# Two transformer blocks on one core: four modulation tiles leave the second layer's attention, and the overflow flags are read sooner

## The chip, the core and the metric

One core of a Trainium2 chip runs the whole program in one launch. Its engines work side by side and meet at semaphores: TensorE (PE) multiplies matrices into eight PSUM banks B[0] to B[7], VectorE (DVE) and ScalarE (ACT) read the banks and write SBUF, GpSimd (POOL) does small work, and SyncE (SP) issues nearly all transfers from HBM. The metric is device time in microseconds (us), lower is better; a kernel's time is the median of its runs.

## What is computed

The input is a sequence of 256 tokens of width 1024. It goes through two layers of a first block (an even and an odd one) and one layer of a second block. The change lies in the odd layer. Cut to that, the reference is:

```python
def first_block(x, c, ...):
    cs = jax.nn.silu(c)
    for l in range(DEPTH):                                   # DEPTH = 2
        mod = (cs @ ada_w[l] + ada_b[l])[:, None, :]         # 1024 x 6144
        sh1, sc1, g1, sh2, sc2, g2 = jnp.split(mod, 6, axis=-1)
        h = rms_norm(x, norm1_g[l]) * (1.0 + sc1) + sh1
        y = even_mixer(h, ...) if l % 2 == 0 else odd_mixer(h, ...)
        x = x + g1 * y
        h = rms_norm(x, norm2_g[l]) * (1.0 + sc2) + sh2
        x = x + g2 * hier_moe(h, ...)                        # 16 experts, 2 chosen per token
    return rms_norm(x, final_g)

def odd_mixer(h, w_in, w_out, cmp_pos, cmp_w1, cmp_b1, cmp_w2, cmp_b2, cos, sin):
    p = h @ w_in                                             # 1024 x 2608
    ...
    k_cmp = compress_blocks(kc, ...)                         # 15 blocks of 32 tokens, 2-layer network
    v_cmp = compress_blocks(vc, ...)
    o = nsa_attention(q, k_cmp, v_cmp, ks, vs, kw, vw, gates)  # compressed + selected + windowed
    return merge_heads(o) @ w_out
```

The vectors sh, sc and g come from the condition c alone. So the product `cs @ ada_w[l]` depends on no token, and its parts may be computed at any time before they are used.

## The kernel before

**Tiles and the ring.** Nearly all weights come through `ring`, six SBUF slots of 2 MB. `PHASES` lists the weight tiles in the order in which they are loaded and used; tile n goes to slot (n + 1) mod 6. SP issues the load of tile n when tile n - 6 has been used (`slot_free` waits on the one counter `tile_used`), and PE waits for a tile's landing with `landed_tile`. So the list fixes the order of the loads and of their uses together.

**Modulation.** The modulation vectors are made in ten groups, G = 0 to 9. A group has four tiles of 1024 x 512 weights (two in the last two groups). `mod_tile(G, k)` multiplies tile k: eight row chunks of 128 rows, four products of 128 x 128 each, 32 products in all, into 128 columns of a raw bank, B[2] for G = 4. Each product is fp32 and stands in the trace as two instructions, so that a tile is 64 and a chunk is 8. `mod_out(G)` on ACT copies the raw bank to SBUF (`mod_raw(G)`), `mod_turn(G)` turns it with four transposes on PE into B[3], and `mod_columns(G)` on DVE adds the bias and raises `mod_ready`. Group 4 makes g1 and sh2 of the second layer, group 5 makes sc2 and g2.

**The order of the work around the change** is written out by hand, engine by engine. On PE it runs: `small_experts("moe0")` (the first expert stage, which ends with `down(3, 1)` and `scatter(3)`); `moe_rest_pe`, a fallback for more than 64 tokens on one expert that is skipped by a branch on a flag that DVE has computed (`overflows`); a wait for `moe_added`, DVE's last addition to x; the transposes of the normalised tokens (`token_transposes("h2", ...)`), which ACT and DVE write to hT with scale and shift; `fast_project("odin", ...)`, the projection by a seven-product scheme, five tiles, whose sums of weights and rows DVE makes first; the compressed branch (hidden layer of the compressor, then transposes `qkv_group(8)` to `qkv_group(11)`, then 64 small products of queries and compressed keys, which raise `cscore_ready`); and `attention("att1")`.

**Attention of the odd layer.** `attention("att1")` walks 24 items in groups of three: selected scores, windowed scores, compressed values. At step t PE makes the scores of item t, then its share of modulation chunks, then the value product of item t - 3, then the transposes of item t - 2. `MOD_WORK` says which group the shares belong to and over how many steps each group's 32 chunks are spread: `"att1": (4, (12, 12))` is group 4 over steps 0 to 11 and group 5 over steps 12 to 23, 2 or 3 chunks a step. DVE takes the row maxima of the scores (L1477) and scales the probabilities; ACT takes the exponentials (L1014); both copy the turned probabilities to PT (L592).

## Time and profile before

| | |
|---|---|
| Time, median of 3 runs | 1316.29 us (1316.22 to 1320.61) |
| The profiled execution | 1314.97 us, of which the span is 1312.9 us |
| PE busy | 1211.2 us (92%) |
| DVE busy | 496.1 us (38%) |
| ACT busy | 275.1 us (21%) |
| Mean granted TensorE clock | 0.97 of full |
| Modulation tiles (L2349) | 2304 instructions, 85.6 us busy |
| DMA | 357.46 MB, 272 GB/s over the span |

The places that the change touches, on the profile's time axis: the first expert stage's last product ends at 330.3 us; the transposes of h2 start at 335.3; the projection runs to 409.7, the compressed branch from 410.4 to 430.4, the odd attention from 430.5 to 507.

How to read it: a busy share is a mean over stages with different limits, so a change in one stage is priced from that stage's own rows. The profiled execution is one run, 0.1% below the median. A granted clock of 1.00 is 2.4 GHz for TensorE and 0.50 is 1.2 GHz.

### The profile page before, as it was taken

Reading aid. Unit: us, or ns where it says so; the run is one execution under the profiler, and the core shown is the slowest. Engines: PE = TensorE matmul, PEld = TensorE weight load, DVE = VectorE, ACT = ScalarE, POOL = GpSimd, SP = SyncE. Lnnn points to the kernel's source line nnn. Section 1 sums busy time; section 2 is a strip of 40 time slices with the busy share of each in tenths; the row PEclk is TensorE's granted clock in tenths of the full one; section 3 lists DMA queues with packets and bytes.
Section 4 is the critical chain, followed back from the end, with each engine's and each line's share of the span. In section 5 each row is a group of like instructions: output and inputs, shape, how many; then the busy total and the mean of one; then the engine's idle time right before and its main releaser. Section 6 shows DMA issues by size and latency. Waiting matters only on the chain.

```text
span 1312.9 us, 18617 instructions
## 1 busy us (share of the span) xinstructions
PE 1211.2 (92%) x7752; PEld 702.3 (53%) x7752; DVE 496.1 (38%) x1210; ACT 275.1 (21%) x651; POOL 113.8 (9%) x202
## 2 busy tenths in 40 slices
PE   4899989999799899899987999999999699999996
PEld 4788655434687665643446845655544443332333
DVE  1655542113764773411153643331132640201134
ACT  0113421212112462211122121113320211020110
POOL 2110010000111000100000000000000222122121
PEclk8999999999899899899998999999999799999999
DMA  9977949999946563599996333294325489999993
GB/s 354 386 215 244 386 149 356 387 387 387 338 137 218 200 227 138 197 383 387 387 386 243 136 128 122 73 388 143 105 100 209 174 315 409 393 387 397 386 386 148
DMA packets 173805, 357.46 MB, mean 272 GB/s; under 512 B 15845, under 2 KB 20502, under 8 KB 173718
## 3 DMA queue, kind: packets, MB, share of 16 engines
q1 hardware_dynamic: 171710, 353.14, 73.6%
q10 hardware_dynamic: 2008, 3.07, 0.7%
q8 instruction: 66, 1.08, 0.3%
q14 instruction: 21, 0.17, 0.0%
HBM read 355.14 MB, written 1.05 MB: 271 GB/s over the span
## 4 chain that ended last, share of the span: by engine, by line
PE 60%; DVE 5%; DMA 5%; ACT 3%; issue 1%; SPq 0%; POOL 0%; DVEq 0%; ACTq 0%
PE bank L2775 9%; PE bank L2285 7%; PE bank L3071 4%; PE bank L2424 4%; PE bank L2302 4%; PE bank L2549 4%; DMA ring<-in_w_down 3%; PE bank L3131 3%; PE bank L2349 2%; PE bank L2851 2%; PE bank L2598 2%; DMA ring<-in_moe_w_down 1%; PE bank L2519 1%; PE bank L2717 1%; PE bank L2416 1%
## 5 line engine op out<-in xcount | busy, mean ns | idle before, releaser
L2775 PE MATMUL bank<-ring,A 128*64 128x512 f32 x512 | 115.2, 597 | 1.7 <-DVE pb L1884 1.7
L2549 PE MATMUL bank<-ring,A 128*64 128x512 f32 x512 | 116.0, 598 | 0.0
L2285 PE MATMUL bank<-ring,OT 128*128 128x512 f32 x224 | 97.2, 593 | 1.3 <-ACT OT L1292 0.8
L2349 PE MATMUL bank<-ring,cact 128*32 128x128 f32 x2304 | 85.6, 305 | 9.9 <-DMA ring<-in_ada_w 7.5
L841 POOL TENSOR_TENSOR rstd<-rstd,nhalf 128x1 f32<-128x1 f32 x20 | 15.7, 787 | 796.6 <-DVE rstd L1416 796.5
L2349 PEld LDWEIGHTS bank<-ring,cact 128*32 128x32 f32 x2304 | 70.7, 123 | 24.0 <-issue 15.6
L2775 PEld LDWEIGHTS bank<-ring,A 128*64 128x64 f32 x512 | 34.8, 136 | 71.7 <-issue 70.8
L2285 PEld LDWEIGHTS bank<-ring,OT 128*128 128x128 f32 x224 | 42.2, 190 | 53.5 <-issue 52.5
L2549 PEld LDWEIGHTS bank<-ring,A 128*64 128x64 f32 x512 | 34.3, 136 | 65.3 <-issue 64.2
L2302 PE MATMUL bank<-ring,hT 128*128 128x256 f32 x264 | 62.6, 392 | 2.3 <-ACT hT L966 2.3
L2598 PE MATMUL bank<-ring,pb 128*64 128x512 f32 x256 | 57.7, 597 | 0.2
L2302 PEld LDWEIGHTS bank<-ring,hT 128*128 128x128 f32 x264 | 51.7, 198 | 9.8 <-issue 2.5
L2424 PE MATMUL bank<-ring,hT 128*128 128x512 f32 x128 | 55.8, 594 | 0.0
L3071 PE MATMUL bank<-hT,ring 128*128 128x256 f32 x256 | 55.8, 380 | 0.0
L3071 PEld LDWEIGHTS bank<-hT,ring 128*128 128x128 f32 x256 | 48.5, 190 | 6.7 <-issue 0.2
L2302 PE MATMUL bank<-gate,A 128*128 128x256 f32 x176 | 40.0, 380 | 3.0 <-DVE A L1363 3.0
L3131 PE MATMUL bank<-ring,hT 128*128 128x512 f32 x96 | 42.6, 593 | 0.0
L2262 PE MATMUL bank<-ident,pb 128*128 128x128 f32 x128 | 21.7, 332 | 20.5 <-DVE pb L1424 14.9
L2424 PEld LDWEIGHTS bank<-ring,hT 128*128 128x128 f32 x128 | 24.2, 190 | 29.1 <-issue 29.0
L966 ACT ACTIVATE hT<-bank,modc 128x128 f32<-128x128 f32 x48 | 17.9, 459 | 95.2 <-PE bank L2262 93.9
L592 DVE COPY PT<-bank 128x384 f32<-128x384 f32 (+1 forms) x34 | 17.7, 522 | 53.2 <-PE bank L2441 50.9
L2302 PEld LDWEIGHTS bank<-gate,A 128*128 128x128 f32 x176 | 33.3, 190 | 8.2 <-DVE A L1363 3.8
(503 smaller groups left out, 1895.4 us busy)
## 6 DMA issues: line engine op xcount, KB each, us to landing
ring<-in_ada_w SPq DMA_DIRECT2D x24, 2048.0 KB, 9.3
ring<-in_moe_w_gate SPq DMA_DIRECT2D x32, 1024.0 KB, 12.3
ring<-in_moe_w_up SPq DMA_DIRECT2D x32, 1024.0 KB, 14.2
ring<-in_moe_w_down SPq DMA_DIRECT2D x16, 2048.0 KB, 19.8
ring<-in_w_gate SPq DMA_DIRECT2D x16, 2048.0 KB, 11.2
ring<-in_w_up SPq DMA_DIRECT2D x16, 2048.0 KB, 11.2
ring<-in_w_down SPq DMA_DIRECT2D x16, 2048.0 KB, 20.4
ring<-in_w_in SPq DMA_DIRECT2D x13, 2048.0 KB, 19.6
```

Source lines behind the costliest of these rows:

```text
L966: ins = a.activation(hT[:, c, rows], bank[:, i * P:(i + 1) * P], ACT.Identity, bias=modc[:, shift, c:c + 1], scale=modc[:, scale, c:c + 1])
L2262: ins = nc.tensor.transpose(trans_bank(k)[:, i * P:(i + 1) * P], src[:, tt, c0:c0 + P], ident[:])
L2285: ins = mm(B[2 * (m % 2) + tt][:], lhs[:, c, tt * P:(tt + 1) * P], w[:, c, :], start=c == 0, stop=c == C - 1)
L2302: ins = mm(bank[:, 0:256], lhs[i], rhs[:, i, :], start=i == 0 and not more, stop=i == 3, skip_group_check=more)
L2349: ins = mm(B[MOD_RAW_BANK[G]][32 * q:32 * (q + 1), k * P:(k + 1) * P], cact[:, c0 + c:c0 + c + 1].broadcast_to([P, 32]), w[:, c, q * P:(q ...
L2424: ins = mm(B[2 + tt][:], hT[:, c, tt * P:(tt + 1) * P], w[:, c, :], start=c == 0, stop=c == C - 1)
L2549: ins = mm(B[b][64 * odd:64 * (odd + 1), :], wide_h[c][:, slot:slot + 64], w[:, 2 * pair + odd, :, r, :], start=c == 0, stop=c == C - 1)
L2598: ins = mm(B[r][64 * b:64 * (b + 1), :], hidT_small[half][k][:, slot:slot + 64], w[:, 2 * r + b, :], start=k == 0, stop=k == 1)
L2775: ins = mm(B[b][64 * odd:64 * (odd + 1), :], wide_h[c][:, slot:slot + 64], w[:, 2 * pair + odd, r, :], start=c == 0, stop=c == C - 1)
L2851: ins = mm(B[r][64 * b:64 * (b + 1), :], hidT_wide[half][k][:, slot:slot + 64], w[:, 2 * r + b, :], start=k == 0, stop=k == 3)
L3071: ins = mm(B[2 * (m % 2) + a // 2][:, (a % 2) * T:(a % 2 + 1) * T], w[:, c, a * P:(a + 1) * P], hT[:, c, :], start=c == 0, stop=c == C - 1)
L3131: ins = mm(B[4 + u % 2][:], hT[:, c, (u % 2) * P:(u % 2 + 1) * P], w[:, c, :], start=c == 0, stop=c == C - 1)
```

## The change

Group 4 leaves the attention. Its first two tiles are used right behind the first expert stage, ahead of the wait for `moe_added`, into B[1]; ACT copies their half to PT, and PE waits for that copy before the second projection tile writes B[1]. The third tile stands between `qkv_group(9)` and `qkv_group(10)`, the fourth behind the products of the compressed values; both go to B[2], and ACT copies their half behind the compressed keys. The turn is done behind the 64 score products, and `mod_columns(4)` on DVE behind the compressed softmax in step 0 of the attention. Group 5 is spread over steps 0 to 19 in place of 12 to 23. On the loads' side, two of the eight tiles now stand ahead of the five projection tiles. In both small expert stages PE reads the overflow flag ahead of `down(3, 1)` and not behind `scatter(3)`; in the last stage the place of the read stays.

```diff
-          ("odin", 5), ("cmp", 2), ("mod_c", 8), ("odout", 2), ...
+          ("mod_c", 2), ("odin", 5), ("cmp", 2), ("mod_c_rest", 6), ("odout", 2), ...
...
 def mod_tile_of(G, k):
+    if G == 4 and k >= 2:
+        return TILE["mod_c_rest"] + k - 2
     return MOD_TILE[G] + k
...
     def mod_raw(G):
+        if G == 4:
+            return PT_flat[:, 256:768]
...
-    MOD_WORK = {"att0": (1, (4, 4)), "att1": (4, (12, 12)), "att2": None}
+    MOD_WORK = {"att0": (1, (4, 4)), "att1": (5, (20,)), "att2": None}
...
@@ block.sync
+        columns(p["ada_w"][1], TILE["mod_c"], 2048, 2)
         columns(p["od_w_in"][0], TILE["odin"], 0, 5)
...
-        columns(p["ada_w"][1], TILE["mod_c"], 2048, 8)
+        columns(p["ada_w"][1], TILE["mod_c_rest"], 2048 + 1024, 6)
...
@@ block.scalar
         trans_out("h2", modulated(1, 0))
+        tile_ready(act, mod_tile_of(4, 1))
+        a.copy(mod_raw(4)[:, 0:256], B[1][:, 0:256]).then_inc(s["mod_half_out"], 1)
...
         a.activation(kcmpT[:], B[6][:, 0:60], ACT.Identity, bias=b2k[:, 0:1]).then_inc(s["act_once"], 1)
+        tile_ready(act, mod_tile_of(4, 3))
+        a.copy(mod_raw(4)[:, 256:512], B[2][:, 256:512]).then_inc(s["mod_raw_out"], 1)
...
@@ block.vector
-        attention("att1", compressed_softmax)
+        def beside_first():
+            compressed_softmax()
+            mod_columns(4)
+        attention("att1", beside_first)
...
@@ block.tensor, fast_project
+                if (name, j) == ("odin", 1):
+                    pe.wait_ge(s["mod_half_out"], 1)
                 product(B[j % 2], a11, b11).then_inc(s["fast_product"], 1)
...
@@ small_experts
             for q in range(1, 4):
                 down(q, 0)
                 scatter(q - 1)
+                if q == 3:
+                    over = overflows(pe, name)
                 down(q, 1)
             scatter(3)
-            moe_rest_pe(name)
-        def moe_rest_pe(name):
+            moe_rest_pe(name, over)
+        def moe_rest_pe(name, over):
...
-            over = overflows(pe, name)
             with pe.If(over > 0):
...
+                if not large:
+                    pe.wait_ge(s["moe_added"], i + 1)
...
         small_experts("moe0")
+        for k in range(2):
+            mod_tile(4, k)
         pe.wait_ge(s["moe_added"], 1)
...
-        for g in range(8, 12):
+        for g in range(8, 10):
+            qkv_group(g)
+        mod_tile(4, 2)
+        for g in range(10, 12):
             qkv_group(g)
...
         ins.then_inc(s["vcmp_ready"], 1)
+        mod_tile(4, 3)
         pe.wait_ge(s["act_once"], ACT_ONCE["kcmp_out"])
...
         ins.then_inc(s["cscore_ready"], 1)
+        mod_turn(4)
         pe.wait_ge(s["cscore_out"], 1)
         attention("att1")
```

The same on PE's own list of instructions, at three places. The first is the end of the first expert stage. Before, the read of the flag (TENSOR_LOAD and two register instructions) stands behind the last products of `scatter(3)`, right ahead of the branch over the fallback:

```order
L2618 MATMUL bank<-A_parts,pb_parts 128x512
L2618 MATMUL bank<-OT_parts,pb_parts 128x512
L2618 MATMUL bank<-A_parts,pb_parts 128x512
L604 TENSOR_LOAD flag [waits flag_ready]
L604 ISA x2
L2665 COMPARE_AND_BRANCH
```

Now it stands behind `scatter(2)`, and the second half of the last expert weights, `down(3, 1)`, is queued behind it:

```order
L2634 MATMUL bank<-OT_parts,pb_parts 128x512
L2634 MATMUL bank<-A_parts,pb_parts 128x512
L608 TENSOR_LOAD flag [waits flag_ready]
L608 ISA x2
L2614 MATMUL bank<-ring,pb 64x512 [waits landed0]
L2614 MATMUL bank<-ring,pb 64x512 x7
```

Behind the fallback (its last rows are the products with `zeros` and a branch that are skipped) PE's list before goes on with the transposes of h2, which wait for DVE's x:

```order
L2681 COMPARE_AND_BRANCH
L2700 MATMUL bank<-ident,zeros 128x512 x4
L2665 UNCONDITIONAL_BRANCH
L2262 MATMUL bank<-ident,pb 128x128 [waits tr_act,xn_ready,moe_added]
L2262 MATMUL bank<-ident,pb 128x128 x3
```

Now the two modulation tiles (rows with `cact`) stand ahead of them and wait only for their own landing; the wait for `moe_added` that appears at the branch lies inside the skipped part:

```order
L2717 MATMUL bank<-ident,zeros 128x512 x4
L2682 UNCONDITIONAL_BRANCH [waits moe_added]
L2365 MATMUL bank<-ring,cact 32x128 [waits landed1,mod_raw_out]
L2365 MATMUL bank<-ring,cact 32x128 x31
L2365 MATMUL bank<-ring,cact 32x128 [waits landed2]
L2365 MATMUL bank<-ring,cact 32x128 x31
L2276 MATMUL bank<-ident,pb 128x128 [waits tr_act,xn_ready,moe_added]
L2276 MATMUL bank<-ident,pb 128x128 x3
```

The second place is the end of the compressed branch on PE. Before, the products of the compressed keys and values (`w2c`) are followed by the score products (`kcmpT`) and by the first scores of the attention (`A`):

```order
L3028 MATMUL bank<-OT,w2c 128x60 [waits tr_act,tr_dve]
L3028 MATMUL bank<-OT,w2c 128x60
L3033 MATMUL bank<-w2c,OT 15x64 x8
L3043 MATMUL bank<-kcmpT,A 128x15 [waits vcmp_out,act_once]
L3043 MATMUL bank<-kcmpT,A 128x15 x31
L2392 MATMUL bank<-A 128x128 [waits max_ready,cscore_out]
```

Now the fourth tile stands between values and score products, and the turn (`PT`) between these and the first scores:

```order
L3052 MATMUL bank<-OT,w2c 128x60 [waits tr_act,tr_dve]
L3052 MATMUL bank<-OT,w2c 128x60
L3057 MATMUL bank<-w2c,OT 15x64 x8
L2365 MATMUL bank<-ring,cact 32x128 [waits landed5]
L2365 MATMUL bank<-ring,cact 32x128 x31
L3068 MATMUL bank<-kcmpT,A 128x15 [waits vcmp_out,act_once]
L3068 MATMUL bank<-kcmpT,A 128x15 x31
L2377 MATMUL bank<-ident,PT 128x128 [waits mod_ready,mod_raw_out]
L2377 MATMUL bank<-ident,PT 128x128 x3
L2408 MATMUL bank<-A 128x128 [waits max_ready,cscore_out]
```

The third place is the start of the attention on PE. Before, steps 0, 1 and 2 carry 8, 12 and 12 modulation products (2, 3 and 3 chunks):

```order
L2392 MATMUL bank<-A 128x128 [waits max_ready,cscore_out]
L2392 MATMUL bank<-A 128x128
L2394 MATMUL bank<-A 128x256 x2
L2349 MATMUL bank<-ring,cact 32x128 [waits landed2,mod_raw_out]
L2349 MATMUL bank<-ring,cact 32x128 x7
L2392 MATMUL bank<-A 128x128 [waits max_ready]
L2392 MATMUL bank<-A 128x128
L2394 MATMUL bank<-A 128x256 x2
L2349 MATMUL bank<-ring,cact 32x128 [waits landed2]
L2349 MATMUL bank<-ring,cact 32x128 x11
L2349 MATMUL bank<-ring,cact 32x128 [waits landed2]
L2349 MATMUL bank<-ring,cact 32x128 x11
```

Now they carry 4, 8 and 4 (1, 2 and 1 chunks), of group 5:

```order
L2408 MATMUL bank<-A 128x128 [waits max_ready,cscore_out]
L2408 MATMUL bank<-A 128x128
L2410 MATMUL bank<-A 128x256 x2
L2365 MATMUL bank<-ring,cact 32x128 [waits landed0,mod_raw_out]
L2365 MATMUL bank<-ring,cact 32x128 x3
L2408 MATMUL bank<-A 128x128 [waits max_ready]
L2408 MATMUL bank<-A 128x128
L2410 MATMUL bank<-A 128x256 x2
L2365 MATMUL bank<-ring,cact 32x128 [waits landed0]
L2365 MATMUL bank<-ring,cact 32x128 x7
L2365 MATMUL bank<-ring,cact 32x128 [waits landed0]
L2365 MATMUL bank<-ring,cact 32x128 x3
```

Over the whole attention a step goes from 2 or 3 chunks to 1 or 2.

## Rows read from the trace of the kernel before

**Rows 1.** The chain that ended last, by engine (page, part 4)
```profile
PE 60%; DVE 5%; DMA 5%; ACT 3%; issue 1%; SPq 0%; POOL 0%; DVEq 0%; ACTq 0%
```

**Rows 2.** Attention, the chain in order of time: start, us, what
```profile
453.81 1.17 ACT hT L1014 x5
457.69 0.57 PE bank L2349 x16
462.69 1.17 ACT Pm L1014 x5
480.74 1.17 ACT hT L1014 x5
```

**Rows 3.** Attention, the timeline: start, us, instructions, [idle before, releaser]
```profile
464.26 0.65 PE L2416 MATMUL bank<-PT,vcmp 15*64 15x256 f32 x4 [0.46 <-ACT PT L592]
```

**Rows 4.** Timeline from the expert stage's end to the projection
```profile
333.18 0.06 DVE L1709 MEMSET mark<- 128x1 f32 x1 [0.30 <-DVE stats L1685]
335.33 3.65 PE L2262 MATMUL bank<-ident,pb 128*128 128x128 f32 x16 [5.01 <-DVE pb L1426]
336.46 1.50 ACT L966 ACTIVATE hT<-bank,modc 128x128 f32<-128x128 f32 x4 [9.35 <-PE bank L2262]
339.02 1.37 DVE L1335 TENSOR_SCALAR hT<-bank,modc 128x128 f32<-128x128 f32 x4 [0.34 <-PE bank L2262]
345.48 3.72 PE L2302 MATMUL bank<-gate,A 128*128 128x256 f32 x16 [2.05 <-DVE A L1363]
```

**Rows 5.** Windows: us, busy PE, PEld, DVE, ACT, POOL (instructions), PEclk, DMA, GB/s
```profile
334.00:335.00 1.00, 0.00 (x0) 0.00 (x0) 0.87 (x3) 0.00 (x0) 0.98 (x2) 0.52 1.04 385
425.00:426.00 1.00, 1.00 (x22) 1.00 (x21) 0.00 (x0) 0.00 (x0) 0.00 (x0) 1.00 1.06 389
426.00:427.00 1.00, 1.00 (x15) 1.00 (x14) 0.00 (x0) 0.00 (x0) 0.00 (x0) 0.60 1.04 383
427.00:428.00 1.00, 1.00 (x13) 1.00 (x12) 0.00 (x0) 0.00 (x0) 0.00 (x0) 0.50 1.12 403
436.00:437.00 1.00, 1.00 (x36) 0.88 (x28) 0.93 (x7) 0.44 (x3) 0.00 (x0) 0.78 0.06 16
```

**Rows 6.** Later stages, the chain: one modulation tile, two, eight transposes
```profile
536.53 0.87 PE bank L2262 x8
546.97 3.57 PE bank L2349 x64
556.82 3.67 PE bank L2349 x128
```

**Rows 7.** SP: second projection load issued; its time to landing; next load's
```profile
311.58 5.28 SPq L619 DMA_DIRECT2D ring<-in_od_w_in  x1
ring<-in_od_w_in SPq DMA_DIRECT2D x1, 2048.0 KB, 19.8
ring<-in_od_w_in SPq DMA_DIRECT2D x1, 2048.0 KB, 20.1
```

**Rows 8.** SP around its own read of the flag, second expert stage
```profile
654.90 5.29 SPq L619 DMA_DIRECT2D ring<-in_moe_w_down  x1
661.01 55.06 SPq L619 DMA_DIRECT2D ring<-in_w_in  x7
```

**Rows 9.** Timeline of the compressed branch and the attention's start
```profile
417.42 1.09 PE L2240 MATMUL bank<-ident,pb 128*128 128x128 f32 x8
419.68 1.07 PE L2240 MATMUL bank<-ident,pb 128*128 128x128 f32 x8 [1.17 <-ACT A L1175]
424.24 5.27 PE L3043 MATMUL bank<-kcmpT,A 64*128 64x15 f32 x64 [0.60 <-DVE vcmp L2029]
430.45 0.80 PE L2392 MATMUL bank<-A 64*128 64x128 f32 x4 [0.94 <-DVE pb L2036]
474.41 0.17 DVE L1450 TENSOR_TENSOR modc<-bank,cols 128x16 f32<-128x16 f32 x1
474.65 0.06 DVE L1459 MEMSET mark<- 128x1 f32 x1
```

More of the change, by code:

```diff
@@ L47 @@
 PHASES = [("mod_a", 4), ("evin", 6), ("mod_b", 8), ("evout", 2), ("mod_h2", 4), ("moe0", 24),
-          ("odin", 5), ("cmp", 2), ("mod_c", 8), ("odout", 2), ("mod_h4", 4), ("moe1", 24),
+          ("mod_c", 2), ("odin", 5), ("cmp", 2), ("mod_c_rest", 6), ("odout", 2), ("mod_h4", 4), ("moe1", 24),
           ("xbc", 4), ("z", 2), ("qkv", 3), ("mod_gated", 4), ("ssdo", 2), ("gates", 4), ("atto", 1),
@@ L86 @@
     LANDED[_n] = _count[slot_of(_n)]
-MOD_TILE = [TILE["mod_a"], TILE["mod_b"], TILE["mod_b"] + 4, TILE["mod_h2"], TILE["mod_c"], TILE["mod_c"] + 4,
+MOD_TILE = [TILE["mod_a"], TILE["mod_b"], TILE["mod_b"] + 4, TILE["mod_h2"], TILE["mod_c"], TILE["mod_c_rest"] + 2,
             TILE["mod_h4"], TILE["mod_gated"], TILE["mod_merged"], TILE["mod_last"]]
@@ L2348, in mod_tile @@
                 for q in range(4):
-                    ins = mm(B[MOD_RAW_BANK[G]][32 * q:32 * (q + 1), k * P:(k + 1) * P],
+                    ins = mm(B[1 if G == 4 and k < 2 else MOD_RAW_BANK[G]][32 * q:32 * (q + 1), k * P:(k + 1) * P],
                              cact[:, c0 + c:c0 + c + 1].broadcast_to([P, 32]), w[:, c, q * P:(q + 1) * P],
@@ L2931, in wide_experts @@
             scatter(3)
-            moe_rest_pe("moe2")
+            moe_rest_pe("moe2", overflows(pe, "moe2"))
         def cols_turned(t):
```

## The prediction, made before the changed kernel was run

> **What bounds the kernel now.** I read the chain that ended last first: it names what the end of the kernel waited for. 60% of the span on it is PE, DVE, DMA and ACT together 13% [rows 1], so PE time that stands on the chain is worth its full length, and PE time beside it nothing. The question for each moved tile is therefore where the chain runs there. The change touches three stretches, and I read each in its own rows.
>
> In the odd attention the chain comes back in periods of three items: the last exponentials of one of its scores start at 453.81 and at 462.69, 8.88 us apart [rows 2]. Within a period it holds PE only from the compressed value product to the windowed scores; the rest is DVE maxima, ACT exponentials and the copy to PT. Of the three modulation shares of a period only one stands on the chain, that of the step with the selected scores: two chunks, 0.57 us [rows 2]. The others end before ACT's copy: PE still waits 0.46 us for it [rows 3].
>
> Behind the expert stage PE waits 5.01 us for DVE to finish x [rows 4]. In that idle time the granted clock falls from 1.00 (2.4 GHz) to 0.50 (1.2 GHz), at 334.0 by its mean of 0.52 in the window from there [rows 5], 3.7 us after PE's last product. So the 16 transposes take 3.65 us, and eight at full clock 0.87 [rows 4, 6]. The chain then goes through ACT's and DVE's copies to hT and DVE's sums to the first product that waits for these, at 345.48 [rows 4].
>
> The compressed branch is a chain of short steps between PE, ACT and DVE, in which PE waits 1.17, 0.60 and 0.94 us, among others [rows 9]. At the end the clock falls again, near 426.2, two us into the 64 score products: 22 of them run in a us at full clock and 13 at half [rows 5].
>
> **The change, term by term.** A tile of 64 instructions takes 3.67 / 2 = 1.83 us at full clock and 3.57 at half [rows 6].
>
> *Two tiles behind the expert stage.* They need 3.67 us and find 5.01 idle, from 330.3 to 335.3. Their loads take the places in SP's order that the first two projection tiles had. The second of these was issued at 311.58 and landed 19.8 us later, at 331.4 [rows 7], before the first tile ends (332.2). So the tiles end near 334.0 and cost nothing: DVE's last additions hide them. The first projection tile comes two places later: issued at 316.9 and landed after 20.1 us, at 337.0 [rows 7]; DVE needs it behind its copies, past 339. Each later tile comes 10.7 us later too, but lands every 5.3 us, while the five are used over some 70 (335 to 409.7).
>
> The gain here is the clock. PE idles only 1.3 us instead of 5.0, so I take the transposes at full clock. Then eight are ready at 336.35, and DVE's two copies of 1.37 end near 339.2 instead of 340.4 (339.02 + 1.37) [rows 4, 6]; ACT's two of 1.50, from 335.9, end at 339.0. **-1.2 us.** If the clock falls all the same: 0.
>
> *The flags.* PE's read before stood in idle time, in both stages. Now `down(3, 1)` is queued behind it, then `scatter(3)`, and DVE's x behind that; in moe1 nothing is won in return. The trace doesn't show PE's read. The nearest row is SP's own: from the end of one load's issue (660.19) to the next (661.01) pass 0.82 us, which hold a read and its skip [rows 8]. The skip alone takes DVE at most 0.30 [rows 4], so a read is at most some 0.5. Of that PE may hide a part, since products are still running behind its sequencer. Bounds 0 and 0.82 for each stage; I take 0.25. **+0.5 us.**
>
> The Trainium skill ("DMA: Bandwidth & Descriptors", latency and other measured facts) gives a register load a floor of some 600 ns. By it the two reads would cost 1.2 and the sum would be 0.7 higher; no row here shows PE's own.
>
> *Third tile.* It starts at 418.5 and ends at 420.33, where `qkv_group(10)` started at 419.68, after 1.17 us of idleness [rows 9]. **+0.65 us** (2.4 at half clock).
>
> *Fourth tile.* From 423.64 to 425.47, where the score products started at 424.24 [rows 9]. **+1.23 us** (3.0 at half).
>
> *Score products.* Before them PE now does a dense tile in place of waiting. The fall behind the expert stage came 3.7 us after the last dense work; 64 products need 64 / 22 = 2.9 us at full clock [rows 5]. So I expect the fall, if any, behind them: 2.9 instead of 5.27 us. **-2.37 us**; 0 if it falls where it did. This is the largest term and the least sure: what went before the fall was short work with gaps, not idleness, so the 3.7 us are only the nearest row.
>
> *The turn* needs 0.5 us at full clock (half of the eight in rows 6), 0.9 at half, in PE's wait of 0.94 for DVE's scores [rows 9]. **0.** ACT's two copies fall in its idle time; the 128x256 one at the projection is followed by a wait for PE. **0.**
>
> *`mod_columns(4)`* takes 0.30 us on DVE [rows 9]. It now stands in step 0 of the attention, where DVE goes from the compressed softmax at once to the maxima of item 1, for which ACT waits. **+0.30 us.**
>
> *Attention.* Steps 3, 6, 9 and 18 keep their two chunks; 12 and 15 lose one each, 0.285 us apiece; in step 21 the turn of group 5 stands instead of two chunks. Around steps 12 and 13, where group 4 was turned, two periods took 18.05 us (462.69 to 480.74) instead of 17.76 [rows 2]; this 0.29 goes too. **-0.86 us.** Steps 0 to 2 wait for DVE, so their fewer chunks save nothing.
>
> Sum: -1.2 + 0.5 + 0.65 + 1.23 - 2.37 + 0.30 - 0.86 = **-1.75 us**. From the profiled execution, 1314.97, that is 1313.2; it lies 0.1% under the median of the runs, and from the median, 1316.29, the forecast is **1314.5 us**. The four tiles are 7.3 us of PE time, but PE time there was mostly not what the attention waited for.
>
> **Rivals.**
>
> *A. The sum as above:* 1314.5, 0.50.
>
> *B. The clock falls within the score products as before.* They follow the same short steps, and one tile may not be enough. Then the sum is +0.62 and the time 1316.9: the two late tiles cost what the rest brings. 0.20.
>
> *C. Slower: the first two tiles are late, because PE comes slowly out of the skip.* The branch now has dense work behind it, and any delay x eats into the 1.34 us between 3.67 and 5.01. The sum turns positive at x = 3.1. For: the part skipped is long, and the wait of 5.01 us would have hidden anything up to that. Against: DVE's skip took 0.30 [rows 4]. At x = 4 the clock would have fallen, the tiles take 7.1, end at 341.5, and the transposes start 6.1 late: -1.75 + 6.1 = +4.4, 1320.7. 0.09.
>
> The Trainium skill ("Runtime: NRT & Kernel Launch", instruction fetch mechanics) says that a taken branch to outside the fetched window stalls until its target page is fetched; it gives no time. No row here shows such a stall of PE.
>
> *D. The attention is bound by PE after all.* Then all 7.3 us leave it instead of 0.86: -8.2, 1308.1. For: PE is on the chain in every period. Against: the 0.46 us waits [rows 3], which show that the freed time falls between. 0.06.
>
> *E. The attention's start stays at half clock longer,* since its first three steps carry 4 chunks instead of 8, and the clock rose near 436.4 [rows 5], while PE ran the last of these. If one period runs at half clock, some 3 us: 1317.5. 0.10. Something else: 0.05.
>
> **How the numbers follow.** The time is A's. A has bounds of its own: reads free, 1314.0; reads at 0.82 each, 1315.6; chunks of the other steps worth a little, 1313. The range takes in B and E, which makes 0.80, and the runs' own scatter: 1311.8 to 1318.8. 0.5% (6.6 us) is about what this kernel's measurement can tell from no change. Below 1309.7 lies only D: faster 0.06. C would have to be larger than worked out to pass 1322.9: slower 0.02. Within 0.5%: 0.92.
>
> **What would show it.** In the profile after: tiles of modulation from 330.3 to about 334, the clock at 1.00 through the transposes, and these in 1.8 us; the first product that waits for the sums 1.2 us sooner; the score products in 2.9 us at 1.00 (B: 5.3); periods of 8.88 in the attention that shrink only where a selected-score step lost a chunk (D: all periods shorter); PE's idle time ahead of `down(3, 1)` longer by the read. The prediction is wrong if the tiles start over 1.3 us after the last scatter, if a projection tile is waited for, or if the attention's period changes by more than a few tenths.

## The result, and the profile after

The change made the kernel slower: 1324.49 us (1322.91 to 1327.92, 5 runs) against 1316.29 (1316.01 to 1320.61, 5 runs) on the same chip, ratio 1.0049, 95% interval 1.0028 to 1.0070. On another chip it was 1327.69 against 1317.51, ratio 1.0090 (1.0066 to 1.0115). The forecast was 1314.5, so the time lies outside the range and on the other side.

The profiled execution took 1327.92 us, the longest of the five runs; its span is 1325.8, 12.9 more than before, where the medians differ by 8.2. So the table says where the time went in this one execution, whose loss is larger than that of the medians. I cut both profiles at places that stand in both programs. The marks are starts of products; the two scatter products and the last matrix product are taken at their ends.

| from the mark before, to | before | after | difference |
|---|---|---|---|
| from the start of the span, to the end of the last scatter product of the first expert stage | 330.33 | 329.07 | -1.26 |
| **E**: to the first projection product that waits for DVE's sums | 15.15 | 19.41 | +4.26 |
| to the compressor's hidden layer | 64.88 | 66.58 | +1.70 |
| **C**: to the attention's first score | 20.09 | 20.36 | +0.27 |
| **A**: to the first product of the output projection | 78.44 | 88.13 | +9.69 |
| to the last scatter product of the second expert stage | 175.81 | 174.01 | -1.80 |
| to the last matrix product | 616.82 | 616.82 | 0 |

The first, third and sixth row hold no matrix product that the change moves. Their granted clock differs: its mean is 0.97 before and 0.99 after in the first, 1.00 and 0.97 in the third, 0.97 and 0.99 in the sixth. The third is 66.59 in the profile of `flags_only` below as well, and 64.93 in a second profile of the changed kernel, so it goes with the execution and not with the change. What the change did is in E, C and A.

The timeline of TensorE in the changed kernel, which answers to [rows 3, 4]; start, us, instructions, idle time before and its releaser:

```profile
321.24 0.39 PE L2634 MATMUL bank<-A_parts,pb_parts 128*128 128x512 f32 x1
321.56 3.65 PE L2614 MATMUL bank<-ring,pb 128*64 128x512 f32 x16
...
328.68 0.39 PE L2634 MATMUL bank<-A_parts,pb_parts 128*128 128x512 f32 x1
333.10 6.58 PE L2365 MATMUL bank<-ring,cact 128*32 128x128 f32 x128 [4.04 <-issue]
339.62 1.97 PE L2276 MATMUL bank<-ident,pb 128*128 128x128 f32 x16
341.96 3.69 PE L2316 MATMUL bank<-ring,hT 128*128 128x256 f32 x16 [0.38 <-ACT hT L971]
348.48 4.10 PE L2316 MATMUL bank<-gate,A 128*128 128x256 f32 x10 [2.83 <-DVE A L1372]
...
443.32 0.85 PE L2457 MATMUL bank<-ident,tmp 128*128 128x128 f32 x6 [3.22 <-DVE tmp L1515]
453.12 0.65 PE L2432 MATMUL bank<-PT,vcmp 15*64 15x256 f32 x4 [1.27 <-ACT PT L596]
463.53 0.65 PE L2432 MATMUL bank<-PT,vcmp 15*64 15x256 f32 x4 [1.27 <-ACT PT L596]
...
510.64 0.65 PE L2432 MATMUL bank<-PT,vcmp 15*64 15x256 f32 x4 [1.26 <-DVE PT L596]
512.71 1.40 PE L2432 MATMUL bank<-PT,pb 128*64 128x256 f32 x8 [0.61 <-DVE PT L596]
```

The two tiles do not follow the last scatter product, which ends at 329.07: PE idles 4.04 us, and the releaser is "issue", that is, no semaphore and no load that the profile shows. They take 6.58 us in place of 3.67, and the transposes come 10.55 us behind the scatter product in place of 5.00.

What PE does in these 4.04 us is on record, though not in the timeline, which leaves branches out. The view of the branch over the fallback has it, as an instruction of PE's sequencer (PEldq). The first row is the kernel before, the second the changed one; the time in ns stands three times, as minimum, median and maximum of one execution, and then the start in us:

```profile
L2665 PEldq COMPARE_BRANCH  x1: 6311/6311/6311, 328.8 to 328.8; - x1
L2682 PEldq COMPARE_BRANCH  x1: 6259/6259/6259, 326.7 to 326.7; - x1
```

The branch takes 6.3 us in both. Before, it ran from 328.81 to 335.12, that is to 4.79 us behind the last scatter product, and DVE's first normalised tokens came at 335.23: the wait for DVE hid the branch with 0.11 us to spare. Now it runs from 326.67 to 332.93, 3.86 us behind the scatter product, and the tiles start 0.17 us later.

Windows of the changed kernel; the number behind POOL is the granted clock (1.00 is 2.4 GHz, 0.50 is 1.2 GHz):

```profile
332.00:333.00 1.00, 0.00 (x0) 0.00 (x0) 0.86 (x6) 0.00 (x0) 0.36 (x1) 0.50 1.05 383
431.00:434.00 3.00, 3.00 (x58) 3.00 (x56) 0.00 (x0) 1.51 (x2) 0.00 (x0) 1.00 1.05 386
434.50:437.50 3.00, 3.00 (x20) 1.72 (x20) 2.53 (x9) 0.60 (x1) 0.00 (x0) 0.50 1.05 386
441.00:444.00 3.00, 0.68 (x6) 0.64 (x6) 2.32 (x12) 1.86 (x8) 0.00 (x0) 1.00 1.05 386
444.80:447.80 3.00, 3.00 (x29) 1.47 (x26) 1.96 (x10) 1.00 (x5) 0.00 (x0) 0.50 0.28 101
451.00:454.00 3.00, 1.73 (x19) 0.88 (x18) 2.64 (x8) 1.98 (x9) 0.00 (x0) 1.00 0.86 270
455.00:458.00 3.00, 3.00 (x28) 1.49 (x26) 1.20 (x8) 0.97 (x6) 0.00 (x0) 0.50 0.80 303
465.20:468.20 3.00, 3.00 (x28) 1.61 (x28) 1.25 (x9) 0.81 (x4) 0.00 (x0) 0.50 0.00 0
475.50:478.50 3.00, 3.00 (x22) 1.59 (x24) 1.40 (x9) 0.65 (x2) 0.00 (x0) 0.50 0.01 3
486.00:489.00 3.00, 3.00 (x36) 1.91 (x32) 1.76 (x9) 1.38 (x7) 0.00 (x0) 1.00 1.05 406
513.00:523.00 10.00, 8.80 (x42) 5.99 (x39) 0.97 (x2) 1.21 (x3) 0.00 (x0) 0.50 0.01 2
```

The clock is at 0.50 before the two tiles start, so they run cold. It stays at 1.00 through the score products. The attention begins at 0.50, as before, and is back at 1.00 by 438; then the clock falls once in each of four periods and again at the end. Within the periods a slow stretch has PE busy all the time (3.00 of 3.00), and the stretches at 1.00 ahead of it hold idle time (0.68 and 1.73 busy of 3.00).

The chain in order of time in the changed kernel, compressed branch and attention, which answers to [rows 2, 9] (of the maxima, line 1486, the first of each windowed score):

```profile
423.21 1.88 PE bank L2365 x64
428.96 1.80 PE bank L2365 x62
430.77 3.68 PE bank L3068 x64
434.44 1.05 PE bank L2377 x4
437.12 0.29 DVE tmp L1486
...
440.62 0.29 DVE Pm L1486
...
449.63 0.29 DVE tmp L1486
...
460.04 0.29 DVE hT L1486
...
470.49 0.29 DVE Pm L1486
...
480.71 0.29 DVE tmp L1486
...
489.37 0.29 DVE hT L1486
```

From the second of these rows on, periods are 10.41, 10.45 and 10.22 us where the clock falls, and 8.66 where it doesn't (480.71 to 489.37), against 8.88 before.

### The profile page after: what moved, and what is told of

The parts are those of the page before. It is cut to its first block, busy times and chain, and to the rows that moved or that the text cites. A ratio compares the mean times of both kernels' runs of the same rounds, so it can differ in the third digit from the quotient of the medians.

```text
span 1325.8 us, 18619 instructions
## 1 busy us (share of the span) xinstructions
PE 1217.3 (92%) x7752; PEld 704.4 (53%) x7752; DVE 496.2 (37%) x1210; ACT 275.3 (21%) x652; POOL 113.8 (9%) x202
## 3 DMA queue, kind: packets, MB, share of 16 engines
HBM read 355.14 MB, written 1.05 MB: 269 GB/s over the span
## 4 chain that ended last, share of the span: by engine, by line
PE 58%; DMA 6%; DVE 5%; ACT 2%; issue 1%; SPq 0%; POOL 0%; DVEq 0%; ACTq 0%
PE bank L2794 8%; PE bank L2299 7%; DMA ring<-in_w_down 5%; PE bank L3097 4%; PE bank L2440 4%; PE bank L2316 4%; PE bank L2565 4%; PE bank L3157 3%; PE bank L2365 2%; PE bank L2614 2%; DMA ring<-in_moe_w_down 1%; PE bank L2432 1%; PE bank L2870 1%; PE bank L2535 1%; PE bank L2736 1%; PE bank L2457 1%
## 5 line engine op out<-in xcount | busy, mean ns | idle before, releaser
L2614 PEld LDWEIGHTS bank<-ring,pb 128*64 128x64 f32 x256 | 17.7, 137 | 36.2 <-issue 30.3
## 6 DMA issues: line engine op xcount, KB each, us to landing
ring<-in_w_in SPq DMA_DIRECT2D x13, 2048.0 KB, 19.6
```

Of the source, the lines that this page charges most:

```text
L2614: ins = mm(B[r][64 * b:64 * (b + 1), :], hidT_small[half][k][:, slot:slot + 64], w[:, 2 * r + b, :], start=k == 0, stop=k == 1)
```

## Experiments

E, C and A are the three distances of the table above, each from one profile. "Ratio" is to the kernel before on the same chip, with its 95% interval; it is worked out from all the runs and is not the quotient of the two medians. The median of the kernel before was 1317.64 beside the first four kernels, 1315.75 beside the next four, 1317.51 beside the four after these and 1316.41 beside the last.

| kernel | median | ratio | E | C | A |
|---|---|---|---|---|---|
| flags_only | 1318.56 | 1.0007 (0.9987 to 1.0026) | 15.15 | 20.00 | 78.43 |
| no_skip | 1323.69 | 1.0053 (1.0031 to 1.0076) | 13.85 | 23.13 | 91.92 |
| after_dense | 1327.45 | 1.0077 (1.0054 to 1.0101) | 19.45 | 20.86 | 86.80 |
| before_thin | 1317.75 | 1.0004 (0.9984 to 1.0024) | 14.80 | 22.92 | 77.11 |
| spread_24 | 1319.78 | 1.0035 (1.0009 to 1.0061) | 19.39 | 20.62 | 80.14 |
| dense_24 | 1324.43 | 1.0049 (1.0029 to 1.0068) | 19.27 | 22.41 | 79.89 |
| before_20 | 1322.61 | 1.0036 (1.0017 to 1.0055) | 15.15 | 24.50 | 86.36 |
| cmp_only | 1323.63 | 1.0039 (1.0021 to 1.0057) | 15.15 | 22.36 | 83.96 |
| tiles_first | 1327.42 | 1.0079 (1.0051 to 1.0106) | 19.40 | 20.39 | 90.88 |
| fill_start | 1320.78 | 1.0024 (1.0006 to 1.0041) | 19.41 | 20.50 | 78.19 |
| no_skip_fill | 1313.97 | 0.9979 (0.9956 to 1.0001) | 13.85 | 22.88 | 77.31 |
| after_again | 1327.69 | 1.0090 (1.0066 to 1.0115) | 19.26 | 20.87 | 83.99 |
| front_loaded | 1315.30 | 0.9980 (0.9961 to 0.9999) | 14.94 | 20.79 | 77.69 |

C differs by up to 4 us with the moment at which the clock falls in the compressed branch: `before_20` and `before_thin` have the branch of the kernel before, and 24.50 and 22.92.

**flags_only.** The read alone.

```diff
+                if q == 3:
+                    over = overflows(pe, name)
                 down(q, 1)
```

> The kernel before with one part of the change alone: in the two small expert stages PE reads the overflow flag ahead of down(3, 1). Theory 1 (the read stands behind products that are still running, and costs nothing): the gap between scatter(2) and down(3, 1) stays at 0.31 us as in the kernel before, and the time is 1316.3, within 0.3. Theory 2 (each read costs what the prediction took): the gap grows by 0.25 in both stages, 1316.8. Theory 3 (each read costs 0.6): 1317.5.

Theory 1 holds by the rows; the time, 1318.56 against 1317.64, can't tell half a us. E and A are those of before, and `down(3, 1)` follows `scatter(2)` at the same distance: 0.32 us from start to start in the two first rows of the changed kernel's timeline above, 0.31 at that place before, and 0.32 in the second expert stage of both kernels. The reads cost nothing: in the changed kernel PE's sequencer reads the first flag at 317.71, for 0.49 us, while products are still running, and `down(3, 1)` starts 3.9 us later.

**no_skip.**

```diff
             scatter(3)
-            moe_rest_pe(name, over)
+            if name != "moe0":
+                moe_rest_pe(name, over)
```

> The changed kernel without PE's fallback behind the first expert stage (so it leaves out what PE would do for more than 64 tokens on one expert, which these inputs do not have); the read of the flag and the waits of the two tiles stay. Theory 1 (the 4.04 us of idleness ahead of the two tiles are the way out of the skipped fallback): the tiles start within 0.5 us of the last scatter product and take 3.7 us at full clock, the 16 transposes take 2.0 us, and from the last scatter product's end to the first projection product that waits for DVE's sums pass 13.5 to 14.5 us in place of 19.4; the time falls by 5 to 7 us to 1317.5 to 1319.5, since the odd attention stays as slow as it is. Theory 2 (the tiles wait for their loads or for a semaphore): the idleness of 4 us stays, and the time with it, 1324.

In the stage theory 1 holds in each number: tiles 0.3 us behind the last scatter product's start, 3.70 us long, transposes in 1.94, E 13.85. The median did not fall by 5 to 7 us. The runs spread from 1316.00 to 1332.23, the profile shows one of the longest (1331.40) with falls in most periods of the attention (91.92), and the changed kernel itself did not run on this chip. The price is read better from the pair `fill_start` and `no_skip_fill` below.

**after_dense.** `again` multiplies a chunk of the tile at hand into B[3] once more.

```diff
+                    if name == "att1" and t >= 2:
+                        again(G, k, chunks[:1], (2, 3, 3)[t % 3] - len(chunks))
                     mod_tile(G, k, chunks)
```

> The changed kernel with throwaway work: in steps 2 to 19 of the odd attention PE repeats a chunk's products into an unused bank, so that each step carries 2 or 3 chunks again as in the kernel before; nothing is left out. Theory 1 (with 1 or 2 chunks a step the granted clock falls once in each period, and that is what makes the periods long): with more work on PE the clock stays at 1.00 through these steps, the periods go back from 10.4 to between 8.8 and 9.1 us, and the time falls by 7 to 10 us, to 1314.5 to 1317.5. Theory 2 (the periods are long for another reason, as DVE's or ACT's work or a bank they share): the periods stay at 10.4 or grow by the added products, and the time is 1324 to 1328.

Neither theory. Five of the seven periods came back to 8.88 or 8.89 us, as theory 1 has it, but the attention took 86.80: the first period 10.41, the last 10.41, and from the last windowed scores to the output projection 18.61 us (13.28 before). What is left of the loss stands at the start, where the clock stays at 0.50 to 447.6, and around the steps that carry no chunk, 20 to 23.

**before_thin.**

```diff
+                    if name == "att1":
+                        chunks = [c for c in chunks if c in (0, 2, 5, 7)]
```

> The kernel before with half of the modulation products left out in the odd attention (chunks 1, 3, 4 and 6 of each tile, of both groups), so that a step carries 1 or 2 chunks and not 2 or 3; the values of the modulation are then not those of the reference. Theory 1 (fewer products let the granted clock fall in every period): although 7.3 us of PE work are gone, periods grow from 8.88 to some 10.4 us, and the time to 1321 to 1326. Theory 2 (the slow clock comes from how the compressed branch now ends, with the turn and the tile ahead of the attention): periods stay at 8.88 or shrink by a few tenths, and the time is 1313.5 to 1316.3.

Theory 1 falls. Windows of this kernel inside the attention:

```profile
455.00:458.00 3.00, 2.81 (x30) 1.73 (x30) 1.94 (x12) 2.08 (x10) 0.00 (x0) 1.00 1.05 406
500.00:513.00 13.00, 10.42 (x103) 7.01 (x102) 6.47 (x24) 6.57 (x24) 0.00 (x0) 1.00 0.68 244
```

With half of the products gone no period has a fall; periods are 8.66 us and A is 77.11. So 7.3 us of PE work were worth 1.3 in the attention, and few chunks alone don't bring the falls. PE waits 1.52 us at the attention's start here, without a fall. The question became where chunks are missing.

**spread_24**, and **dense_24** (with the `again` of after_dense, steps 2 to 23).

```diff
-    MOD_WORK = {... "att1": (5, (20,)), ...}
+    MOD_WORK = {... "att1": (5, (24,)), ...}
```

> The changed kernel with group 5 spread over all 24 steps of the odd attention, 1 or 2 chunks a step, in place of steps 0 to 19; nothing is left out. Times are beside the kernel before on the same chip, to which the changed kernel stood at +0.5%; the attention is counted from its first score to the first product of the output projection (78.4 us before, 88.1 after). Theory A (the loss in the attention comes from its last four steps, which the change leaves without modulation, so that the granted clock falls there): the fall at the end goes, the attention takes 82 to 85 us, and the time is 3 to 5 us below that of the changed kernel. Theory B (1 or 2 chunks a step are too few everywhere): the attention takes 87 to 92 us, the time is that of the changed kernel.

Theory A: the fall at the end is gone (13.29 us from the last windowed scores to the output projection, 17.37 in the changed kernel), and A is 80.14, below what A had asked for. The clock stays at 0.50 from the start to 448.1, and one fall remained inside, after an idle time of 1.17 us.

> The changed kernel with group 5 spread over 24 steps and with repeated chunks into an unused bank in steps 2 to 23, so that each of these steps carries 2 or 3 chunks as in the kernel before; nothing is left out. Theory A (end) and theory B (too few everywhere) both expect the attention back at 78.5 to 81 us, and the time 7 to 9 us below the changed kernel, which leaves some 4 us over the kernel before for the late tiles behind the expert stage. Theory C (the loss in the attention has another cause than the products beside it): 86 us and no gain.

The attention came back as both theories had it (79.89, periods of 8.88 behind the first). The time did not: from the second expert stage's last product to the end this profile takes 621.2 us, and `after_dense` too, where before and the changed kernel take 616.8; PE waits there 5.7 us in all for the last weights in both, 3.3 in the changed kernel and 2.7 before, which is about half of it. Why repeated products in the attention should move that is open.

**before_20.**

```diff
-    MOD_WORK = {... "att1": (4, (12, 12)), ...}
+    MOD_WORK = {... "att1": (4, (12, 8)), ...}
```

> The kernel before with group 5 spread over steps 12 to 19 of the odd attention, 4 chunks a step, and none in steps 20 to 23; nothing is left out, and nothing else of the change is in it. Theory A (end): the granted clock falls to 0.50 behind step 21, the last four steps and the gate's products take 3 to 5 us longer, the attention 81 to 84 us; the time is 1320 to 1323 where the kernel before is at 1317.6. Theory B (too few everywhere): steps 0 to 19 are as dense as before or denser, so only the end can lose, 78.5 to 80 us, and the time is within 1.5 us of the kernel before.

Theory A. The end of the attention in this kernel, timeline and windows:

```profile
498.16 0.65 PE L2416 MATMUL bank<-PT,vcmp 15*64 15x256 f32 x4 [1.19 <-ACT PT L592]
...
508.63 0.65 PE L2416 MATMUL bank<-PT,vcmp 15*64 15x256 f32 x4 [2.13 <-DVE PT L592]
510.80 1.55 PE L2416 MATMUL bank<-PT,pb 128*64 128x256 f32 x8 [0.62 <-DVE PT L592]
```

```profile
500.00:502.00 2.00, 2.00 (x12) 1.17 (x10) 0.78 (x7) 0.13 (x1) 0.00 (x0) 0.50 1.08 411
511.00:521.00 10.00, 8.80 (x41) 5.80 (x40) 0.97 (x2) 1.21 (x3) 0.00 (x0) 0.50 0.01 2
```

The clock falls twice, from 499.6 to 503.1 and from 509.8 to the end. Moving the chunks of the last four steps into the eight before them costs 6.9 us in medians (1322.61 against 1315.75). Not all of it is the falls: of the 7.9 that A grew in this profile, 1.7 are the three periods behind 465.12, which hold the steps of 4 chunks (28.58 us in place of 26.93), and 6.3 the last period and the end.

**cmp_only.**

```diff
         for g in range(8, 10):
             qkv_group(g)
+        mod_tile(4, 0)
...
+        mod_tile(4, 1)
...
+        if name == "att1":
+            if t < 8:
+                return [(4, 2 + t // 4, [2 * (t % 4), 2 * (t % 4) + 1])]
+            t -= 8
+            return [(5, t // 4, [2 * (t % 4), 2 * (t % 4) + 1])] if t < 16 else []
```

> The kernel before with only the two tiles of the compressed branch moved (the first two of group 4, to the two places where the changed kernel has its third and fourth); the other six tiles stay in the odd attention, 2 chunks in each of its 24 steps; the expert stage and the flags are as before, and nothing is left out. From the start of the compressor's hidden layer to the first score pass 20.0 to 20.4 us, as before, in all theories. Theory A (end): every step has its chunks, so the attention takes 78 to 79.5 us, and the time is within 1.5 us of the kernel before. Theory B (fewer chunks than before are too few): the granted clock falls in some periods, the attention takes 82 to 88 us, and the time is 4 to 8 us above the kernel before.

Theory A falls: the numbers are theory B's (83.96 us, and 7.9 over the kernel before in medians). C, expected at 20.0 to 20.4 in all theories, was 22.36. Timeline and windows:

```profile
441.61 1.51 PE L2446 MATMUL bank<-ident,tmp 128*128 128x128 f32 x6 [2.14 <-DVE tmp L1511]
...
460.69 0.64 PE L2354 MATMUL bank<-ring,cact 128*32 128x128 f32 x16 [1.64 <-ACT hT L948]
...
509.91 1.55 PE L2421 MATMUL bank<-PT,pb 128*64 128x256 f32 x8 [0.61 <-DVE PT L597]
```

```profile
441.80:444.80 3.00, 3.00 (x18) 2.02 (x21) 1.88 (x6) 0.69 (x3) 0.00 (x0) 0.50 0.59 214
455.00:458.00 3.00, 2.69 (x36) 1.88 (x36) 1.74 (x10) 2.49 (x10) 0.00 (x0) 1.00 0.00 0
462.20:465.20 3.00, 3.00 (x15) 2.02 (x14) 0.89 (x4) 0.48 (x1) 0.00 (x0) 0.50 0.81 307
```

Two falls stand behind idle times: at the start, where PE waits for DVE's first probabilities (2.14 here, 3.22 in the changed kernel), and where it waits for ACT's copy of group 4. Periods between them are 8.88, so two chunks a step are not too few everywhere, as theory B has it. That gave theory I: the falls begin with idle time at the attention's start. A third fall, from 509.8 to 513.3, does not fit it: the last four steps carry two chunks each, PE's waits there (0.30, 0.68 and 0.61 us) are no longer than in `spread_24` (0.74, 0.46 and 0.61), which has no fall, and the end takes 14.64 us. What brought it is open.

**tiles_first.**

```diff
             scatter(3)
+            if name == "moe0":
+                for k in range(2):
+                    mod_tile(4, k)
             moe_rest_pe(name, over)
```

> The changed kernel with its first two tiles ahead of the branch over the fallback, right behind the last scatter product, and not behind the branch; nothing is left out. Theory S (PE needs 4 us to get out of the skipped fallback, wherever it stands): the tiles start within 0.5 us of the last scatter product's end and take 3.7 us at full clock, then PE idles 4 us, and the transposes start 7.7 to 8.2 us behind the last scatter product (5.0 in the kernel before, 10.5 in the changed one); the first projection product that waits for DVE's sums stands 17 to 18 us behind it (19.4 in the changed kernel), so the time is 1.5 to 2.5 us below the changed kernel. Theory L (the 4 us were a wait of the tiles for their loads or a semaphore): the tiles start late here too, and the transposes 10 us behind the last scatter product.

Timeline:

```profile
331.61 3.70 PE L2365 MATMUL bank<-ring,cact 128*32 128x128 f32 x128
340.93 3.65 PE L2276 MATMUL bank<-ident,pb 128*128 128x128 f32 x16 [5.63 <-issue]
```

The tiles start at once, so it was not their load: theory S. But PE idles 5.63 us here and not 4, the clock fell meanwhile, the transposes stand 9.25 us behind the scatter product, and nothing is won. The branch itself is as long as in the other kernels:

```profile
L2685 PEldq COMPARE_BRANCH  x1: 6274/6274/6274, 334.5 to 334.5; - x1
```

It starts 0.8 us ahead of the end of PE's last product, and in the changed kernel 2.4 us ahead of it. So less of it lies under running products.

**fill_start**, and **no_skip_fill**, the same without the fallback as in no_skip.

```diff
-    MOD_WORK = {... "att1": (5, (20,)), ...}
+    MOD_WORK = {... "att1": (5, (24,)), ...}
...
+                    if name == "att1" and t == 2:
+                        again(G, k, chunks[:1], 8)
```

> The changed kernel with group 5 spread over all 24 steps, 1 or 2 chunks a step, and with eight repeated chunks into an unused bank in step 2 alone, where PE idled 3.2 us in the changed kernel; nothing is left out. Theory I (the falls inside the attention begin with that idle time and then repeat, since a fall delays the windowed scores and so leaves PE one long piece of idleness in the next period): no fall behind step 3, periods of 8.66 us from the second on, the attention 77.5 to 79.5 us in place of 88.1, and the time 7 to 9 us below the changed kernel (3 to 5 us over the kernel before, which is the late start of the two tiles behind the expert stage). Theory B (1 or 2 chunks a step are too few everywhere): periods of 10.2 to 10.5 us in places, the attention 82 us or more.

> As fill_start, and PE's fallback behind the first expert stage is left out (what it would do for more than 64 tokens on one expert, which these inputs do not have). If the late start behind the skipped branch and the attention's falls are the two losses of the change and there is no third, both are gone: 13.9 us from the last scatter product to the first product that waits for DVE's sums, 77.5 to 79.5 us of attention, 20.3 to 20.6 from the compressor's hidden layer to the first score, and a time 0 to 2.5 us below the kernel before, as the prediction had it. If there is a third loss, the time stays 3 us or more above the kernel before with these stages as said.

In the attention both are as theory I had it. Windows of fill_start:

```profile
455.00:458.00 3.00, 3.00 (x36) 1.99 (x36) 1.83 (x10) 1.38 (x6) 0.00 (x0) 1.00 1.02 395
500.00:520.00 20.00, 17.42 (x128) 10.72 (x125) 6.81 (x26) 8.13 (x27) 0.00 (x0) 1.00 0.30 106
```

Periods are 8.66 and 8.67 from the second on, though these steps carry 1 or 2 chunks; in the first the clock is at 0.50 to 444.9. And the first rows behind the expert stage in no_skip_fill:

```profile
331.51 3.70 PE L2365 MATMUL bank<-ring,cact 128*32 128x128 f32 x128
336.58 1.94 PE L2276 MATMUL bank<-ident,pb 128*128 128x128 f32 x16 [1.37 <-issue]
345.43 5.41 PE L2316 MATMUL bank<-gate,A 128*128 128x256 f32 x16 [2.84 <-DVE A L1372]
```

With both losses taken away the median is 3.5 us below the kernel before in place of 10.2 above it on the same chip (`after_again`, below); expected were 0 to 2.5, and the interval of the ratio reaches 1.0001, so that a gain is not shown. C was 22.88, over the 20.6 expected. In medians of this chip the attention's falls cost 1327.69 - 1320.78 = 6.9 us and the skip 1320.78 - 1313.97 = 6.8, of which E shows 5.6.

**after_again.** The changed kernel, no edit.

> The changed kernel once more, beside the three others on the same chip. The idleness of 4.0 us ahead of the two tiles is in the program and comes back: 19.4 us from the last scatter product to the first product that waits for DVE's sums. The attention's falls come back at its end (17 us or more from the last windowed scores to the output projection), and in its first periods in at least one place; the attention takes 84 to 90 us. If the falls seen in the first profile were chance, the attention takes 77 to 80 us here. The time is 6 to 10 us above the kernel before.

E and the slow end came back (17.77 us from the last windowed scores), and one period of 10.39, the first; A is 83.99, at the lower end of what was expected. This profile shows the shortest of the six runs. Its first period is long for another reason than in the first profile: the clock does not rise and fall again, it stays at 0.50 from the attention's start to 446.5. Behind it no period has a fall, though PE waits 1.27 us in the second, as in the first profile. So the falls between are partly chance; E and the end are long in both profiles.

**front_loaded.** cmp_only with other steps: two tiles in steps 0 to 2, group 5 behind them.

```diff
+            if t < 3:
+                return [(4, 2, [0, 1, 2, 3]), (4, 2, [4, 5, 6, 7]), (4, 3, [0, 1, 2, 3, 4, 5, 6, 7])][t:t + 1]
...
+            units = range(32 * (t - 3) // 21, 32 * (t - 2) // 21)
```

> The kernel before with two tiles of group 4 in the compressed branch (where the changed kernel has its third and fourth), the other two in steps 0, 1 and 2 of the odd attention (4, 4 and 8 chunks, where the changed kernel idles), and group 5 over steps 3 to 23, 1 or 2 chunks a step; expert stage and flags as before, nothing is left out and no work repeated. Theory I (only idle time at the attention's start and end lets the clock fall there): no fall behind step 3, periods of 8.66 us with one longer for group 4's turn, the attention 77 to 79 us; 15.15 us from the last scatter product to the first product that waits for DVE's sums; the time within 2 us of the kernel before, below it rather than above. Theory B (too few chunks a step): falls in some periods as in cmp_only, the attention 82 us or more, the time 4 to 8 us above the kernel before.

Theory I. Periods of 8.66 to 8.88 behind the first, the clock at 1.00:

```profile
455.00:458.00 3.00, 2.47 (x30) 1.65 (x28) 1.98 (x11) 2.46 (x11) 0.00 (x0) 1.00 0.23 87
500.00:512.00 12.00, 9.64 (x103) 6.49 (x100) 6.00 (x23) 5.78 (x21) 0.00 (x0) 1.00 0.51 176
```

The same two tiles are moved as in cmp_only, which stood 7.9 us above the kernel before; this one has 1315.30 against 1316.41. So the place of the remaining chunks was the loss, not the moved tiles. This version does all the work; its ratio, 0.9980, is just clear of 1 (up to 0.9999).

## Why the prediction was wrong

**Two tiles behind the expert stage cost nothing, and the clock gains 1.2: this step failed.** E grew by 4.26 instead of falling by 1.2. PE idled 3.99 to 4.09 us ahead of the tiles in all six profiles that have them behind the branch. I took the idle time of 5.01 us before for free time; the branch filled 4.79 us of it. The prediction's rival C named this and, at x = 4, a time of 1320.7. It got 0.09 because DVE's skip took 0.30 and because of "No row here shows such a stall of PE", which is wrong: the view of the branch's line before has 6.31 us. The read of the flag now stands earlier, and with it the branch starts 0.88 us earlier against the last product; 4.79 - 0.88 is 3.9, so x was to be had from the kernel before. The Trainium skill ("Runtime: NRT & Kernel Launch", instruction fetch mechanics) has a taken branch stall until its target page is fetched. The traces agree: PE's branches over the three fallbacks ran 43 times in the fifteen profiles, 39 took 3.3 to 6.3 us, and in each of these the DMA records have one transfer of the kind "instruction", 16 KB, which lands 1.3 to 1.5 us before the branch ends; the other four took 0.34 to 0.39 us and have none. Without the branch the step is right: 15.15 - 13.85 = 1.3 us.

**Attention, -0.86, "their fewer chunks save nothing": this step failed too, and by more.** The term itself was about right where the clock holds: 8.66 against 8.88 us a period, A of 77.11 to 78.19 in the kernels without falls, whose chunks are spread otherwise (77.6 by the forecast). Missing was that the chunks beside the chain kept PE busy. I priced freed PE time at nothing; it became idle time, and the clock fell on it. In the changed profile the first four periods grew from 35.55 to 41.36 us (+5.8; starts of the windowed scores), and the end from 13.28 to 17.37 (+4.1), because steps 20 to 23 carry nothing. Rival E had the start at half clock for longer, which is what the first period of the second profile shows (10.39 us against 8.62); a fall that repeats in each period, and the end, were in no rival. `before_20`, `spread_24`, `fill_start` and `front_loaded` show both places. The Trainium skill ("TensorE: Matmul & The Clock Gate", HAM oscillation) describes a loop whose every tile makes PE wait, for a transfer there, and so starts cold each time anew; the trace agrees in kind, with four falls in four periods of the changed kernel's first profile, though its second has none there. That one fall makes the next likelier, because slow score products come late and leave PE one wait of 1.27 us where there were shorter ones, I read from the rows; no run separates it, and the same wait in the second profile brought no fall.

**Score products, -2.37:** right in kind, 5.27 to 3.68 us, so -1.59: 64 of them take 3.68 at full clock and not 64 / 22, since the 22 of a window of 1 us count products that reach over its ends. **The turn, 0:** wrong by little; the clock fell as it began, it took 1.05 us and stood on the chain, in place of a wait of 0.94. **Third and fourth tile:** 1.88 and 1.80 us at full clock, as forecast; the score products start 15.64 us behind the hidden layer and before 13.88, so +1.76 in place of +1.88. C came to +0.27 where the terms gave -0.49.

**Flags, +0.5:** 0, the lower bound. "The trace doesn't show PE's read" is wrong: the view of the read's line before has 0.49 and 0.32 us in the two stages, under the 0.6 a read of the prediction's higher price. Both lay under running products. **`mod_columns`, +0.30:** right; from the first maxima of item 0 to those of item 1 pass 3.50 us (437.12 to 440.62), and before 3.18.

**Sum.** E +4.26 in place of -1.2, A +9.69 in place of -0.56 (with `mod_columns`), C +0.27 in place of -0.49, flags 0 in place of +0.5. Two of the signs that the prediction gave against itself came: the tiles start more than 1.3 us behind the last scatter, and the period changes by more than a few tenths. With the two failing steps taken out, in `no_skip_fill`, the time is 0.21% below the kernel before (0.44% below to 0.01% above), where the forecast said 0.14%. That the two are so near is in part luck: in its profile C took 22.88 us, 3.3 over the 19.6 that the terms give, and the stage behind the attention, which the change leaves alone, was 3.9 shorter than before (171.94).

## What to carry to other kernels

Idle time ahead of an instruction is free only once you know what fills it: here a branch of 6.3 us on PE's queue lay under a wait of 5 us for DVE, and came to light when work was put behind it. The timeline leaves branches out; look up the line of a branch before you move work behind it. Work beside the chain can hold TensorE's clock: before taking it away, look for the place where PE will then wait, and leave it there (here at the start and the end of the attention), rather than spreading it evenly. Compare stage by stage between marks that both programs have; the totals of two profiles hid differences of 1.3 to 1.8 us, in both directions, in stages that were not changed.

## What was not expected of the hardware

PE's branch over the fallback of the first expert stage took 6.18 to 6.31 us in all 13 profiles that have it; the branches of DVE, ACT and SP there took 0.05 to 0.07. The same branch in the second expert stage took 6.17 to 6.25 us in eleven profiles and 0.34 to 0.39 in four, one of them `fill_start`:

```profile
L2695 PEldq COMPARE_BRANCH  x1: 345/345/345, 687.4 to 687.4; - x1
```

In these four no transfer of instructions falls into the branch. Why these four is open.

Half of the attention's modulation products could go without a fall (before_thin), while four steps without them brought two, one of which lasted to the attention's end (before_20).

The time of one kernel goes with its clock: of 29 runs of the kernel before on one chip, the 13 below 1316 us had a mean granted clock of 0.972 and the 11 above 1319 one of 0.967; the shortest, 1312.64, had 0.977 and the longest, 1321.64, 0.965.
